# Delta-rule walk on 64x64 blocks per chunk instead of 128x128 matrices with zero halves, products in two quarters of the array

## The edit

Each head's matrices are kept as 128x64: the two 64x64 blocks of a tile's chunks stand one above the other, and the zero quarters are gone. Masks, identity and level masks shrink likewise. Every product of two such matrices becomes two matmuls of 64x64 (rows 0 to 63 into output partitions 0 to 63, rows 64 to 127 into 64 to 127). The transposes become products with a 64x64 identity. Masking the scores takes two VectorE operations of 128x512 for a group instead of four, and the adds and copies of the levels take 128x256 instead of 128x512. The solved right-hand sides get a buffer of their own (`gu`, 128x512 as before), and the update of `r` moves behind the update of `mt`. The late walk is changed in the same way.

```diff
+def mul64(pe, out, a, b):
+    for c in range(2):
+        k = slice(CH * c, CH * (c + 1))
+        last = pe.matmul(out[k], a[k], b[k], start=True, stop=True)
+    return last
+
+def turn64(pe, out, a, ident):
+    for c in range(2):
+        k = slice(CH * c, CH * (c + 1))
+        last = pe.matmul(out[k], a[k], ident[k], start=True, stop=True)
+    return last
...
                     for i in range(4):
-                        last = pe.matmul(ps[:, bank(q, 0), P * i:P * (i + 1)], m.bl[q][level % 2][:, i, :], x[:, i, :],
-                                         start=True, stop=True)
+                        last = mul64(pe, ps[:, bank(q, 0), HD * i:HD * (i + 1)], m.bl[q][level % 2][:, i, :], x[:, i, :])
                     last.then_inc(S[f"y_ps{q}"], 1)
                     if level > 1:
                         for i in range(4):
-                            last = pe.transpose(ps[:, bank(q, 1), P * i:P * (i + 1)], x[:, i, :], m.ident)
+                            last = turn64(pe, ps[:, bank(q, 1), HD * i:HD * (i + 1)], x[:, i, :], m.id64)
...
                     if level < LEVELS - 1:
                         for i in range(4):
-                            last = pe.matmul(ps[:, bank(q, 2), P * i:P * (i + 1)], xt[:, i, :], y[:, i, :],
-                                             start=True, stop=True)
+                            last = mul64(pe, ps[:, bank(q, 2), HD * i:HD * (i + 1)], xt[:, i, :], y[:, i, :])
...
                     for i, h in enumerate(heads(q)):
-                        pe.matmul(ps[rows(h), bank(q, 0), P * (i // 2):P * (i // 2 + 1)], gu[:, i, HD:P],
-                                  g[:, i, RB, :], start=True, stop=True)
+                        for c in range(2):
+                            o = 256 + HD * (i // 2)
+                            pe.matmul(ps[rows(h), bank(q, 1 + c), o:o + HD], gu[of_chunk(c), i, HD:P],
+                                      g[of_chunk(c), i, RB, :], start=True, stop=True)
...
-                    act.activation(m.y[q], ps[:, bank(q, 0), :].rearrange("p (a b) -> p a b", a=4),
+                    act.activation(m.y[q], ps[:, bank(q, 0), 0:256].rearrange("p (a b) -> p a b", a=4),
                                    ACT.Copy).then_inc(S[f"y{q}"], 1)
...
-                    for i in range(4):
-                        raw = ps[:, bank(q, i % 2), 256 * (i // 2):256 * (i // 2 + 1)].rearrange("p (a b) -> p a b", a=4)
-                        dve.tensor_tensor(m.g[q][:, i, :, :].rearrange("p a (c b) -> p a c b", c=2), spread(raw, 2, 2),
-                                          wide(m.mask), ALU.mult).then_inc(S[f"score{q}"], 1)
+                    for odd in range(2):
+                        dve.tensor_tensor(m.g[q][:, odd::2, :, :].rearrange("p i a b -> p i (a b)"),
+                                          ps[:, bank(q, odd), :].rearrange("p (i a) -> p i a", i=2), spread(m.mask, 1, 2),
+                                          ALU.mult).then_inc(S[f"score{q}"], 1)
...
                     link(dve.tensor_tensor(m.xt[q], m.g[q][:, :, AB, :], spread(m.lvl[0], 1, 4), ALU.mult))
-                    dve.tensor_tensor(m.xt[q], m.xt[q], spread(m.ident, 1, 4), ALU.add).then_inc(S[f"xt{q}"], 1)
+                    dve.tensor_tensor(m.xt[q], m.xt[q], spread(m.id64, 1, 4), ALU.add).then_inc(S[f"xt{q}"], 1)
```

More of the change, by code:

```diff
@@ L66 @@
 N_PARX = 84
-K_ID, K_ONES, K_MASK, K_LVL, K_IOTA, K_ID64 = 0, 128, 256, 768, 1536, 1552
-N_CON = 1616
+K_ID, K_ONES, K_MASK, K_LVL, K_IOTA, K_ID64 = 0, 128, 256, 512, 896, 912
+N_CON = 976
 SLIPS = 0, 5, 12, 13
@@ L137, in __init__ @@
         self.ones = self.con[:, K_ONES:K_ONES + P]
-        self.mask = self.con[:, K_MASK:K_MASK + 4 * P]
-        self.lvl = [self.con[:, K_LVL + P * i:K_LVL + P * (i + 1)] for i in range(LEVELS)]
+        self.mask = self.con[:, K_MASK:K_MASK + 4 * HD]
+        self.lvl = [self.con[:, K_LVL + HD * i:K_LVL + HD * (i + 1)] for i in range(LEVELS)]
         self.iota = self.con[:, K_IOTA:K_IOTA + TOPK]
@@ L154, in __init__ @@
         self.ll, self.en = at(u, NF, T), at(u + big, NF, T)
[L155 to L159, removed]
+        self.g = [at(u + q * 4608, 4, 4, HD) for q in range(2)]
+        self.bl = [[at(u + q * 4608 + 2048 + 512 * i, 4, HD) for i in range(2)] for q in range(2)]
+        self.x = [at(u + q * 4608 + 3072, 4, HD) for q in range(2)]
+        self.xt = [at(u + q * 4608 + 3584, 4, HD) for q in range(2)]
+        self.y = [at(u + q * 4608 + 4096, 4, HD) for q in range(2)]
+        self.gu = [at(u + q * 4608 + 4096, 4, P) for q in range(2)]
         assert u + 9216 <= COLS
@@ L274, in __init__ @@
         late.vt, late.at_, late.bt, late.kt = (at(b[3] + RW * i, RW) for i in range(4))
-        late.g = at(f2, 4, 4, P)
-        late.bl = [at(f2 + 2048 + 512 * i, 4, P) for i in range(2)]
-        late.x, late.xt, late.y = (at(f2 + 3072 + 512 * i, 4, P) for i in range(3))
+        late.g = at(f2, 4, 4, HD)
+        late.bl = [at(f2 + 2048 + 512 * i, 4, HD) for i in range(2)]
+        late.x, late.xt, late.y = (at(f2 + 3072 + 512 * i, 4, HD) for i in range(3))
+        late.gu = at(f2 + 4096, 4, P)
         late.w1 = at(f2 + 4608, 4, HD)
@@ L824, in unit @@
                     for i in range(4):
-                        last = pe.transpose(ps[:, bank(q, 2), P * i:P * (i + 1)], xt[:, i, :], m.ident)
+                        last = turn64(pe, ps[:, bank(q, 2), HD * i:HD * (i + 1)], xt[:, i, :], m.id64)
                     last.then_inc(S[f"x_ps{q}"], 1)
@@ L850, in unit @@
                         for i in range(4):
-                            last = pe.matmul(ps[:, bank(q, 1), P * i:P * (i + 1)], y[:, i, :], xt[:, i, :],
-                                             start=True, stop=True)
+                            last = mul64(pe, ps[:, bank(q, 1), HD * i:HD * (i + 1)], y[:, i, :], xt[:, i, :])
                         last.then_inc(S[f"xt_ps{q}"], 1)
@@ L855, in unit @@
                         for i, h in enumerate(heads(q)):
-                            for c in range(2):
-                                last = pe.matmul(ps[of_chunk(c), bank(q, 2), HD * i:HD * (i + 1)], g[:, i, AK, of_chunk(c)],
-                                                 m.vt[:, t, cols(h)], start=True, stop=True)
+                            last = mul64(pe, ps[:, bank(q, 2), HD * i:HD * (i + 1)], g[:, i, AK, :], m.vt[:, t, cols(h)])
                         last.then_inc(S[f"w1_ps{q}"], 1)
@@ L864, in unit @@
                     for i in range(4):
-                        last = pe.matmul(ps[:, bank(q, 0), P * i:P * (i + 1)], xt[:, i, :], m.w1_alpha(q, t, i),
-                                         start=True, stop=True)
+                        last = mul64(pe, ps[:, bank(q, 0), P * i:P * (i + 1)], xt[:, i, :], m.w1_alpha(q, t, i))
                     last.then_inc(S[f"gu_ps{q}"], 1)
@@ L869, in unit @@
                     pe.wait_ge(S[f"gu{q}"], t + 1)
-                    gu = y
+                    gu = m.gu[q]
                     for i, h in enumerate(heads(q)):
-                        pe.matmul(ps[rows(h), bank(q, 0), P * (i // 2):P * (i // 2 + 1)], gu[:, i, HD:P],
-                                  g[:, i, RB, :], start=True, stop=True)
+                        for c in range(2):
+                            o = 256 + HD * (i // 2)
+                            pe.matmul(ps[rows(h), bank(q, 1 + c), o:o + HD], gu[of_chunk(c), i, HD:P],
+                                      g[of_chunk(c), i, RB, :], start=True, stop=True)
                     for i, h in enumerate(heads(q)):
-                        out = [ps[of_chunk(c), bank(q, 0), 256 + HD * i:256 + HD * (i + 1)] for c in range(2)]
+                        out = [ps[of_chunk(c), bank(q, 0), HD * i:HD * (i + 1)] for c in range(2)]
                         for c in range(2):
-                            pe.matmul(out[c], g[:, i, RB, of_chunk(c)], gu[:, i, 0:HD], start=True, stop=False)
+                            pe.matmul(out[c], g[of_chunk(c), i, RB, :], gu[of_chunk(c), i, 0:HD], start=True, stop=False)
                         for c in range(2):
-                            last = pe.matmul(out[c], g[:, i, RK, of_chunk(c)], m.vt[:, t, cols(h)], start=False, stop=True)
+                            last = pe.matmul(out[c], g[of_chunk(c), i, RK, :], m.vt[of_chunk(c), t, cols(h)],
+                                             start=False, stop=True)
                     last.then_inc(S[f"o_ps{q}"], 1)
@@ L1120, in unit @@
                     tok = slice(P * t, P * (t + 1))
-                    dve.tensor_tensor(m.r[:, f, tok], m.r[:, f, tok],
-                                      ps[:, bank(q, 0), 0:256].rearrange("p (a b) -> p a b", a=2), ALU.add)
-                    dve.tensor_copy(m.oi[:, t, 256 * q:256 * (q + 1)], ps[:, bank(q, 0), 256:512]).then_inc(S[f"o_out{q}"], 1)
+                    dve.tensor_copy(m.oi[:, t, 256 * q:256 * (q + 1)], ps[:, bank(q, 0), 0:256]).then_inc(S[f"o_out{q}"], 1)
                     for c in range(2):
@@ L1126, in unit @@
```

(79 more changed lines are left out.)

15 lines of the change are left out of this document (7 added, 8 removed).

## The computation

```python
def step(state, inp):                      # scanned over the 512 tokens, per head, state 64x64
    r_t, w_t, k_t, v_t, kk_t, a_t = inp
    sa = jnp.einsum('bhvk,bhk->bhv', state, -kk_t)
    state = (state * w_t[:, :, None, :]
             + sa[..., None] * (kk_t * a_t)[:, :, None, :]
             + v_t[..., None] * k_t[:, :, None, :])
    return state, jnp.einsum('bhvk,bhk->bhv', state, r_t)
...
idx = i1 * N_KEYS + i2                     # PEER: 8 heads x top 16 for each token
u = expert_u[ib]
hid = gelu(einsum('td,thkd->thk', tb, u)) * gb
out = einsum('thk,thkd->td', hid, expert_v[ib])
```

## Where the time went without the edit

| what | value |
|---|---|
| profiled execution: its own time, span | 1961.38 us, 1959.6 us |
| granted TensorE clock, mean | 0.87 |
| PE, DVE, ACT, POOL busy, share of the span | 72%, 65%, 30%, 44% |
| early walk: first masking of scores to last VectorE instruction | 275.69 to 382.20 us |
| first gather of experts waited for in the chain | 549.35 us |
| copy or add of PSUM, 128x512: ACT, DVE | 597 ns, 688 ns |
| add of PSUM, 128x256: DVE | 420 ns |
| chain of waits: DMA of experts, DVE, PE | 30%, 16%, 15% |

### One profiled run, no edit

The page is one execution under the profiler, slowest core; times in us unless marked ns, Lnnn a source line. Parts: engine busy times, 40 slices in busy tenths (PEclk is TensorE's granted clock), DMA queues, the critical chain, the costliest instruction groups (busy, mean ns, idle before and its releaser), DMA issues.

```text
span 1959.6 us, 20955 instructions
## 1 busy us (share of the span) xinstructions
PE 1414.3 (72%) x7172; PEld 748.3 (38%) x7172; DVE 1268.2 (65%) x2762; ACT 593.3 (30%) x1417; POOL 862.0 (44%) x653
## 2 busy tenths in 40 slices
PE   6998858777758878787887875666666666666564
PEld 5775758566524444332444322212222121221111
DVE  2333874413388899866768675777776777777764
ACT  5345323432223333222334232233222222222212
POOL 4321623152155555543444443544454555455542
PEclk9999979889879999888998987987888888787767
DMA  5111450161599999999999999999999999999996
GB/s 215 65 65 43 151 182 2 36 215 67 166 405 409 383 418 411 412 402 421 420 421 395 410 392 376 421 421 421 416 406 420 414 421 405 416 414 412 418 421 265
DMA packets 101194, 635.52 MB, mean 324 GB/s; under 512 B 10944, under 2 KB 18880, under 8 KB 29024
## 3 DMA queue, kind: packets, MB, share of 16 engines
q0 software_dynamic: 73728, 536.90, 66.9%
q1 hardware_dynamic: 27360, 97.28, 13.7%
HBM read 619.33 MB, written 10.62 MB: 321 GB/s over the span
## 4 chain that ended last, share of the span: by engine, by line
DMA 30%; DVE 16%; PE 15%; POOL 4%; issue 4%; ACT 2%; DVEq 1%; POOLq 0%; ACTq 0%
DMA arena<-experts,arena 30%; PE ps L1888 10%; DVE arena L2517 8%; POOL arena L1814 4%; DVEq L2315 1%; PE ps L1843 1%; ACT arena L2289 1%; DVE arena L2374 1%; PE ps L1903 1%; DVE arena L2348 1%; DVE arena L2350 1%; DVE arena L2351 1%; DVE arena L2320 1%; DVE arena L2406 0%; DVE arena L2322 0%
## 5 line engine op out<-in xcount | busy, mean ns | idle before, releaser
L1814 POOL DMA_INDIRECT arena<-experts,arena x512 | 602.7, 1177 | 739.3 <-PE ps L1888 607.3
L1888 PE MATMUL ps<-arena 128*64 128x512 f32 x2048 | 634.6, 751 | 383.3 <-ACT arena L2289 320.2
L2517 DVE CUSTOM_DVE_ANT_0 arena<-arena 128x1024 f32<-128x1024 f32 x512 | 651.8, 1288 | 286.0 <-DMA arena<-experts,arena 278.0
L1888 PEld LDWEIGHTS ps<-arena 128*64 128x64 f32 x2048 | 148.0, 158 | 733.1 <-ACT arena L2289 516.4
L2282 ACT ACTIVATE arena<-arena 128x2 f32<-128x2 f32 x256 | 52.1, 203 | 832.3 <-DVE arena L2517 832.0
L1843 PE MATMUL ps<-arena 128*128 128x256 f32 x512 | 161.7, 433 | 4.9 <-PEq L303 4.9
L2289 ACT ACTIVATE arena<-arena 128x64 f32<-128x64 f32 x512 | 150.2, 340 | 8.4
L1843 PEld LDWEIGHTS ps<-arena 128*128 128x128 f32 x512 | 94.4, 207 | 107.1 <-issue 98.8
L370 POOL TENSOR_TENSOR w_lo<-slab,w_hi_mem 128x2048 fp32r<-128x2048 f32 x11 | 50.3, 4579 | 101.4 <-ACT w_hi_mem L361 101.4
L370 POOL TENSOR_TENSOR w_lo<-slab,w_hi_mix 128x2048 fp32r<-128x2048 f32 (+1 forms) x10 | 46.4, 4644 | 88.6 <-ACT w_hi_mix L361 88.5
L1826 POOL TENSOR_TENSOR arena<-arena 128x512 f32<-128x512 f32 x64 | 68.9, 1077 | 1.2
(11 more groups left out here) (385 smaller groups left out, 2183.3 us busy)
## 6 DMA issues: line engine op xcount, KB each, us to landing
arena<-w_pq SPq DMA_DIRECT2D x32, 512.0 KB, 8.1
slab<-w_in SPq DMA_DIRECT2D x9, 1024.0 KB, 4.9
arena<-experts,arena POOLq DMA_INDIRECT x512, 12.6
tile_spill<-arena SPq DMA_DIRECT2D x22, 256.0 KB, 3.6
slab<-w_mk SPq DMA_DIRECT2D x4, 1024.0 KB, 4.8
slab<-w_mv SPq DMA_DIRECT2D x4, 1024.0 KB, 4.7
slab<-w_out SPq DMA_DIRECT2D x4, 1024.0 KB, 4.8
slab<-w_mq SPq DMA_DIRECT2D x4, 1024.0 KB, 5.0
```

The source lines that it names most:

```text
L1814: pool.indirect_dma_start(m.ring[g % slots], None, dram["experts"], bass.IndirectOffsetOnAxis(ap=m.idx[n % 2][:, c:c + 1], axis=0)).then_i ...
L1888: last = pe.matmul(ps[W * j:W * (j + 1), ACC + half, :], m.spot[b % 2][:, i, :], m.ring[(TOPK * n + GATHERS * b + i) % slots][:, D + 512 * ...
L2517: last = dve.tensor_tensor_reduce(u, u, m.hrep[t][c % ROWS], 1.0, 0.0, ALU.mult, ALU.add, m.dot[n % 2][:, c:c + 1])
```

## A guess before measuring

The prediction took the early walk as exposed, with PE nearly always busy in its levels, and the late walk as mostly hidden. Levels 13, masking 9, solve and apply about 1, late walk 2: 1962 - 25 = 1937 us, range 1926 to 1949.

## Measured

The kernel now needs 1.8% less time.

The kernel after the change took 1926.16 us, the median of four runs (1925.58 to 1926.49), against 1961.98 us for the kernel before, measured with it. The ratio is 0.9817, with a 95% interval of 0.9803 to 0.9832, so the change saves about 36 us. The profiled execution has a span of 1924.7 us and a mean granted TensorE clock of 0.86.

The account below looks back on a forecast made before the run.

Parts of the forecast that it names:

- the levels: Early walk: each level falls by 1.35 us; ten levels in two tiles give 13 us.
- The products set most of the length of a level: Early walk, PE: six steps of 16 64x64 products, 0.48 us each, make 2.9 us of a level.
- A level of 3.3 us: Early walk: a level falls from 4.66 us to about 3.3 us, 1.35 less.
- The copies as the second limit: Level's latency chain: two products at 0.7 us, two ACT copies at 0.38, an add at 0.42, with some waits 3.0.
- Masking, 9 us: Early walk: masking a group costs 4.8 us; halved in width, 2.4 less; four groups give 9 us.
- Solve and apply, 1 us: Solve and apply, counted with the early walk's savings, give about 1 us.
- The late walk, 2 us: Late walk in the PEER stage: savings mostly hidden behind busy DMA engines; 2 us for a few slices with less traffic.
- The other side: Quarters do not overlap or the clock falls: level 5.6 us, levels lose about 10, maskings return 9, time near 1963.

## Looking back

### Why the prediction was right in its mechanism and short in its size

The forecast was 1937 us in a range of 1926 to 1949; the time was 1926.16 us, at the very edge of the range, with 36 us saved where 25 were forecast. The main cause is shown: about 28 of the 36 us come from the early walk, a stage of its own, which went from 106.5 to 78.3 us (14.8 us in the levels of the inverse, 9.1 in masking the scores, 4.3 in the steps behind the levels). With the late walk put back to 128x128 matrices the kernel still saved 30 us (25 to 34; 27.7 by the medians), and with the early one put back it saved 6.7 (4 to 9).

By the two profiles, whose spans differ by 35 us, the sum was 10 us short: 1.8 in the levels, 3.3 in solve and apply, 1.3 in the gathers, 2.9 ahead of the walk, and 0.6 in the rest.

- **The products set most of the length of a level; this held.** The forecast took it from 64x64 products already in the kernel that two quarters of the array work at once, 30 ns for an instruction, and so 0.48 us for a step, which is one product of a group's four heads, 16 recorded instructions. A step took 0.465 us, where the eight long instructions took 0.96. The disputed point, whether it is the two quarters, was tested by order: with the instructions of one quarter issued in runs of 8 the early walk took 9.7 us more, and with every product issued twice, in runs of 16, each instruction added to a run cost 58 ns instead of 29. The Trainium skill, TensorEngine Tiling (Array Packing), section Key Properties, says that different tiles of the array can execute weight loads and matmuls in parallel; by these 29 and 58 ns the traces agree.
- **A level of 3.3 us.** Measured 3.32 us in the first tile and 3.24 in the second, from 4.66 and 4.84. Here some luck helped: the forecast had 2.9 us of PE and 3.0 us for the chain of one group, and did not work out how these make 3.3. Six steps were 2.8 us, and what fills the other half microsecond was not tested apart from the copies and adds below. With the first level of each tile counted in, the levels saved 14.8 us where 13 were put down.
- **The copies as the second limit.** The forecast put the chain of two products, two copies and an add at 3.0 us beside 2.9 us of PE. With copies and adds at 128x512 again, but the short products kept, a level took 3.5 to 3.7 us and the early walk 82.0 us: the chain counts, but most of the fall from 4.66 us stays without the short copies. The Trainium skill, TensorEngine Tiling (Array Packing), section PSUM Bottleneck, warns that tiling does not speed up the evacuation of PSUM, which may become the bottleneck after a fourfold speedup of the products; here, after a twofold one (0.96 to 0.465 us), it is seen in a mild form, 3.7 us of the walk.
- **Masking, 9 us.** Measured 9.1: 19.35 us became 10.25 in two tiles.
- **Solve and apply, 1 us: this term was too small.** Everything behind the first group's last add (the second group's last product, the products with `AK` that give `w1`, solve, apply and the layer norm) took 1.9 us less in the first tile and 2.4 less in the second, 4.3 together.
- **The late walk, 2 us: this term was too small as well.** The forecast read a DMA share of nine tenths or more as "mostly hidden", and gave 2 us for the slices with less traffic. More was to be had: with the old late walk VectorE waited only 5.4 us for data in the first 300 us of gathers and the traffic was 406 GB/s on average; with the new one it waited 29.5 us and the average was 416. First to last gather took 1388.9 and 1389.1 us in the two profiles with the old late walk, and 1385.6, 1382.3, 1381.4 and 1381.8 in four with the new one (the last with its quarters not alternated), about 6 us less. PE's part counts: with every product issued twice the gathers took 1384.7 us with the quarters alternating and 1419.5 with them apart. The 1384.7, with more PE work than before the change but VectorE's short operations, is still 4 us below the old 1388.9 and points to VectorE as the other part; it is one profile, and how the 6 us divide is not shown.
- **2.9 us ahead of the walk** were in no term, and are not shown to be the change's. The first masking began at 272.8 us after the change, and between 274.0 and 279.1 in six other kernels that differ from it only in the walks and their constants. Before the change a GpSimd subtraction ended at 242.8 us, and a VectorE product of 128x2048 that started beside it at 238.4 ended at 244.9, after 6.52 us instead of the 2.29 of its neighbours; ScalarE's exponentials waited for it. After the change the subtraction ended at 245.1 and fell on the next VectorE operation instead, 240.8 to 247.3 us. The Trainium skill, SBUF — State Buffer, section Who interferes with whom, says that a VectorE instruction with two SBUF inputs contends with a GpSimd one that reads SBUF. The Trainium skill, SBUF — State Buffer, section SBUF: two separate sides, says that whichever starts first keeps the shared ports for the whole instruction and the other blocks. Both VectorE operations here ended about 2.2 us behind the subtraction, which agrees; no run here tested it.
- **The other side**, that the quarters would not overlap or the clock would fall, did not happen. The granted clock was at one half for some 9 us around the first masking and 3 us around the second (10 and 7 us before the change), at full for most of the levels, and at one half again from 342 us to the end of the walk at 351, as from 372 to 382 before the change.

### What to carry to other kernels

Block-diagonal matrices of two 64x64 blocks are worth storing without their zeros when a stage is bound by small products: the 16 short instructions of a step took 0.465 us where the eight long ones took 0.96, with neighbouring instructions in different quarters of the array. Put the loop over quarters innermost: in runs of eight instructions to a quarter the same step took 0.575 us. A DMA share near full in the slices of a page doesn't prove that an engine beside it is free: look at whether that engine ever waits for the data, and at the GB/s of the same stretch against the best one.

### What the runs showed of the hardware

- Two runs of eight 64x64 instructions, each run in one quarter, took 0.575 us, and two runs of 16 took 1.51 us. At 58 ns for an instruction behind one in its own quarter that is 10 turns for 16 instructions and 26 for 32: worked out from these two times, about six instructions overlap where one run meets the other. So a wrong order costs less in short runs (36 ns for an instruction) than in long ones (47 ns).
- With runs of 16 in one quarter the granted clock stayed at 0.53 on average over 206 us although PE was busy for 202.7 of them. With the same products alternating it was back at 1.00 within the first levels, from 284 us. What the engine was given differed only in the order of the instructions; why the clock stayed low is open. With runs of 16 it came back only when the levels of a tile were over, 1.00 from 378 to 386 us. In the late walk, among the products of the experts, the kernel with runs of 16 was granted 1.00.
- The order alone made 162 us between these two kernels (1954.36 and 2116.54 us, one run each): 123 in the early walk, where it goes with the clock, and 35 in the gathers.
